# Expert stage: the smallest group's units between the largest group's, with high and low tokens side by side as one stationary operand

### Which function is being tuned?

```python
def _hier_moe(h, rg_w, rg_b, re_w, re_b, w_gate, w_up, w_down):
    ...
    g_val, g_idx = lax.top_k(jax.nn.softmax(g_logits, axis=-1), 1)
    ...
    e_val, e_idx = lax.top_k(jax.nn.softmax(e_logits, axis=-1), TOP_K)
    e_val = e_val / jnp.sum(e_val, axis=-1, keepdims=True)
    weights = g_val[:, None] * e_val
    ...
    for e in range(N_EXPERTS):
        act = jax.nn.silu(hf @ w_gate[e]) * (hf @ w_up[e])      # 1024 x 512 each
        out = out + combine[:, e:e + 1] * (act @ w_down[e])     # 512 x 1024
```

### What does the change do?

The smallest group (`SMALL`) no longer has a stage of its own: in the new stream a slot of the largest group and a slot of the smallest alternate. The smallest group has room for 64 tokens instead of 128; their high parts (64 columns) and low parts (64 columns) form one stationary operand, so two products (by high weights, by low weights) replace three, and the two halves of the result's rows are added afterwards by ScalarE and VectorE. (The low-by-low product is then computed as well.) The output rows of both groups are no longer collected in PSUM over the experts: VectorE adds six 128x512 banks for each expert into a sum in SBUF. All three windows of both groups are put back together in the stage of the next group.

```diff
-WINDOWS = ((0, 1), (2,), (3,), (4,))
+WINDOWS = ((0, 1), (2,), (3,))
+SMALL, HALF = 3, P // 2
-STREAM = [(0, 0), (1, 0), (0, 1), (2, 0), (1, 1), (0, 2), (2, 1), (1, 2), (0, 3), (1, 3), (2, 2), (2, 3)]
+STREAM = [(n, k, e) for e in range(GE) for k in range(3) for n in (0, SMALL)]
+STREAM += [(n, k, e) for n in range(1, LAST + 1) for k, e in (
+    (0, 0), (1, 0), (0, 1), (2, 0), (1, 1), (0, 2), (2, 1), (1, 2), (0, 3), (1, 3), (2, 2), (2, 3))]
...
+GATHER_SMALL_AT = (0, 0, 0, 1)
+GATHER_REST_AT = [(SMALL, 0, 0, PER_SLOT - 1), (0, 1, 0, 0)]
+WEIGHTS_AT = (0, 1, 0, 1)
+PUT_BACK_AT = [(1, 0, 1, 1), (2, 1, 0, 1)]
...
+        silu_after = experts_at(0, 0, end, UNITS)
+        activate_after = [experts_at(0, 1, end, UNITS - 1 + t) for t in range(TT)]
+        turned_after = [experts_at(0, 1, end, UNITS + 1 + t) for t in range(TT)]
+        small_gate_after, small_up_after = (experts_at(SMALL, k, end, UNITS) for k in range(2))
+        small_turned_after = experts_at(SMALL, 1, end, UNITS + 2)
+        rows_after = {FIRST_UNIT[0, 2, e] + end + UNITS + 2 + i: (e, i) for e in range(GE) for i in range(6)}
...
# TensorE
+            def small_products(k, e, q):
+                u = unit_index(SMALL, k, e, q)
+                pe.wait_ge(unit_split.sem, u + 1)
+                for half in range(2):
+                    w_hi, w_lo = (w[:, u % UNITS, half * 512:(half + 1) * 512] for w in (unit_hi, unit_lo))
+                    if k < 2:
+                        i = 2 * q + half
+                        rows, dst, first, last_ = g_pair[:, i, :], bank(("GU"[k], SMALL, e)), i == 0, i == KT - 1
+                    else:
+                        rows, dst, first, last_ = act_pair[:, q, :], bank(("y", SMALL, e, half)), q == 0, q == FT - 1
+                    pe.matmul(dst[:, :], rows, w_hi, start=first, stop=False)
+                    ins = pe.matmul(dst[:, :], rows, w_lo, start=False, stop=last_)
+                ins.then_inc(units_free, 1)
...
+                    if (n, k, e, q) == GATHER_SMALL_AT:
+                        gather(("gC",), range(KT), SORTED, HALF)
+                    if (n, k, e, q) in GATHER_REST_AT:
+                        for i in range(2):
+                            j = 2 * GATHER_REST_AT.index((n, k, e, q)) + i
+                            gather(("gB", j), (2 * j, 2 * j + 1), 2 * P, 2 * P)
...
# VectorE
+            def small_gate_sum(e):
+                dve.wait_ge(small_part.sem, 2 * e + 1)
+                ps = bank(("G", SMALL, e))
+                drains(V.tensor_tensor(small_gate[0:HALF, :], small_gate[0:HALF, :], ps[0:HALF, :], ALU.add), ("G", SMALL, e))
+            def small_activate(e):
+                dve.wait_ge(small_part.sem, 2 * e + 2)
+                ps = bank(("U", SMALL, e))
+                drain_step(V.tensor_tensor(small_up[0:HALF, :], small_up[0:HALF, :], ps[0:HALF, :], ALU.add), ("U", SMALL, e))
+                dve.wait_ge(small_silu.sem, e + 1)
+                small_act.fire(V.scalar_tensor_tensor(small_up[0:HALF, :], small_gate[0:HALF, :],
+                                                      cw_s[0:HALF, SORTED // P, e:e + 1], small_up[0:HALF, :],
+                                                      ALU.mult, ALU.mult))
+            def sum_rows(e, i):
+                slot, hf = i // 2, i % 2
+                key = ("y", 0, e, slot, hf) if slot < TT else ("y", SMALL, e, hf)
+                ps = wait_filled(dve, key)
+                r = y_sum[:, slot, hf * 512:(hf + 1) * 512]
+                if e == 0:
+                    ins = V.tensor_copy(r, ps[:, :])
+                else:
+                    wait_drained(dve, key[:2] + (e - 1,) + key[3:])
+                    ins = V.tensor_tensor(r, r, ps[:, :], ALU.add)
+                drains(ins, key)
...
+            for j in range(STREAM_UNITS):
+                if j in outputs1_before:
+                    take_outputs(1)
+                split_unit(j)
...
+                for tile in range(TT):
+                    if j in activate_after[tile]:
+                        activate(0, activate_after[tile][j], tile)
+                    if j in turned_after[tile]:
+                        split_act(0, turned_after[tile][j], tile)
+                if j in small_gate_after:
+                    small_gate_sum(small_gate_after[j])
+                if j in small_up_after:
+                    small_activate(small_up_after[j])
+                if j in small_turned_after:
+                    small_split_act(small_turned_after[j])
+                if j in rows_after:
+                    sum_rows(*rows_after[j])
...
# ScalarE
+            def small_half(k, e):
+                ps = wait_filled(act, ("GU"[k], SMALL, e))
+                small_part.fire(run((small_gate, small_up)[k][0:HALF, :], ps[HALF:P, :]))
```

More of the change, by code:

```diff
@@ L263, in psum_plan @@
     job(("row",), (5,))
[L264 to L283, removed]
@@ L284, in psum_plan @@
-    return plan, order, by_units, before
-def y_bank(n, tile, half):
-    return (2 + half if tile == 0 else half) if n == 0 else 6 + half
+    for n, k, e in STREAM:
+        for q in range(PER_SLOT):
+            for key, b in claimed_at(n, k, e, q):
+                by = {"G": PER_SLOT, "U": PER_SLOT, "y": PER_SLOT if n in (0, SMALL) else None}.get(key[0])
+                if key[0] == "y" and by is None:
+                    job(key, (b,), before + FIRST_UNIT[n, 2, GE - 1] + PER_SLOT)
+                elif key[0] in "GUy":
+                    job(key, (b,), before + FIRST_UNIT[n, k, e] + PER_SLOT)
+                else:
+                    job(key, (b,))
+            if (n, k, e, q) == GATHER_SMALL_AT:
+                job(("gC",), (4,))
+            if (n, k, e, q) in GATHER_REST_AT:
+                for i in range(2):
+                    job(("gB", 2 * GATHER_REST_AT.index((n, k, e, q)) + i), (6 + i,))
+            if (n, k, e, q) == WEIGHTS_AT:
+                job(("cw",), (1,))
+            if (n, k, e, q) == PUT_BACK_AT[0]:
+                for i in range(4):
+                    job(("acc", i // 2, i % 2), (i,))
@@ new lines, in psum_plan, with claimed_at @@
+    return plan, order, by_units, before
+GATHER_SMALL_AT = (0, 0, 0, 1)
+GATHER_REST_AT = [(SMALL, 0, 0, PER_SLOT - 1), (0, 1, 0, 0)]
+WEIGHTS_AT = (0, 1, 0, 1)
+PUT_BACK_AT = [(1, 0, 1, 1), (2, 1, 0, 1)]
+def claimed_at(n, k, e, q):
+    sets = [(2, 3), (4, 5), (6, 7)]
+    gates, ups, turned = (sets[(2 * e + i) % 3] for i in range(3))
+    if n == 0:
+        if q == 0:
+            return ([(("G", 0, e, t), gates[t]) for t in range(TT)] if k == 0 else
+                    [(("U", 0, e, t), ups[t]) for t in range(TT)] if k == 1 else
+                    [(("y", 0, e, t, half), (gates, ups)[half][t]) for t in range(TT) for half in range(2)])
+        return [(("aT", SMALL, e), turned[0])] if (k, q) == (2, 2) else []
+    if n == SMALL:
+        if q == 0:
+            return [(("GU"[k], SMALL, e), k)] if k < 2 else [(("y", SMALL, e, half), half) for half in range(2)]
+        return [(("aT", 0, e, q - 2), turned[q - 2])] if k == 1 and q >= 2 else []
+    if q == 0:
+        return ([(("GU"[k], n, e, 0), 6 + k)] if k < 2 else
+                [(("y", n, 0, half), 4 + half) for half in range(2)] if e == 0 else [])
+    late = act_turned_at(k, e) if q == PER_SLOT - 1 else None
+    return [] if late is None else [(("aT", n, late, 0), 7)]
@@ L393, in build @@
         ex = shaped(ex_f, 2, NH, T)
-        small = Region(sb("small_vectors", 806), 806)
+        small = Region(sb("small_vectors", 810), 810)
         stat = small.take(4, TT)
@@ L416, in build @@
         among = small.take(GROUPS, GROUPS)
-        cw_s = small.take(SORTED // P, GE)
+        cw_s = small.take(SORTED // P + 1, GE)
         slot_of = small.take(TT)
@@ L562, in build @@
         weighted = Signal("combine_weights_made")
+        small_part, small_silu, small_act = (Signal(n) for n in ("small_half_moved", "small_gate_silu", "small_act_made"))
+        small_high = Signal("small_act_high_made")
+        y_low = Signal("expert_rows_low_made")
         block = ctx.enter_context(nc.Block())
@@ L651, in acts_before, with y_slots, experts_at @@
             return sum(GE * len(w) for w in WINDOWS[:n]) + len(WINDOWS[n]) * e + tile
[L653 to L664, removed]
+        def y_slots(n):
+            return ((0, 0), (1, 1), (SORTED // P, 2)) if n == 0 else ((WINDOWS[n][0], n - 1),)
+        def experts_at(n, k, q, later, experts=range(GE)):
+            return {FIRST_UNIT[n, k, e] + q + later: e for e in experts}
+        end = PER_SLOT - 1
+        rest = range(1, LAST + 1)
+        silu_after = experts_at(0, 0, end, UNITS)
[4 more added lines that the diff above has]
+        rows_after = {FIRST_UNIT[0, 2, e] + end + UNITS + 2 + i: (e, i) for e in range(GE) for i in range(6)}
+        silu1_after = {j: (n, e) for n in rest for j, e in experts_at(n, 0, end, UNITS).items()}
+        activate1_after = {j: (n, e) for n in rest for j, e in experts_at(n, 1, end, UNITS).items()}
```

(159 more changed lines are left out.)

130 lines of the change are left out of this document (58 added, 72 removed).

### Where does the old version spend its time?

The page is one execution under the profiler, slowest core; times in us unless marked ns, Lnnn a source line. Parts: engine busy times, 40 slices in busy tenths (PEclk is TensorE's granted clock), DMA queues, the critical chain, the costliest instruction groups (busy, mean ns, idle before and its releaser), DMA issues.

```text
span 913.1 us, 11300 instructions
## 1 busy us (share of the span) xinstructions
PE 833.1 (91%) x4384; PEld 663.5 (73%) x4384; DVE 560.5 (61%) x884; ACT 456.6 (50%) x738; POOL 66.4 (7%) x112
## 2 busy tenths in 40 slices
PE   4999989899998989889997699999999999999993
PEld 3677877677697859677743688888777767777772
DVE  3173775437476468833416664545567988988896
ACT  2235664224655555533402244344356777777773
POOL 1214021012303000111000000000000000000000
PEclk9999989899997989987789799999999999999998
DMA  9652243445405245061101642455458998998961
GB/s 310 169 194 93 93 146 48 139 141 185 160 26 184 60 172 184 1 228 49 47 0 46 276 173 104 184 184 184 184 191 295 350 345 309 364 356 304 358 259 46
DMA packets 54932, 163.07 MB, mean 179 GB/s; under 512 B 10080, under 2 KB 22624, under 8 KB 50784
## 3 DMA queue, kind: packets, MB, share of 16 engines
q1 hardware_dynamic: 45264, 156.09, 47.1%
q10 hardware_dynamic: 9456, 5.74, 2.9%
q0 software_dynamic: 160, 0.52, 0.1%
HBM read 161.30 MB, written 1.05 MB: 178 GB/s over the span
## 4 chain that ended last, share of the span: by engine, by line
PE 82%; DVE 8%; ACT 4%; DMA 3%; issue 3%; ACTq 0%; DVEq 0%
PE bank L728 14%; PE bank L1131 12%; PE bank L1133 12%; PE bank L1132 12%; PE bank L751 4%; PE bank L753 3%; PE bank L752 3%; PE bank L1070 3%; PE bank L784 3%; DMA weight_ring<-in_w_in 2%; PE bank L1112 2%; DVE unit_low L1249 2%; PE bank L939 2%; PE bank L940 2%; PE bank L941 2%
## 5 line engine op out<-in xcount | busy, mean ns | idle before, releaser
L1249 DVE TENSOR_TENSOR unit_low<-weight_ring,unit_high 128x1024 fp32r<-128x1024 f32 x256 | 309.8, 1225 | 133.8 <-ACT unit_high L1782 130.5
L1782 ACT ACTIVATE unit_high<-weight_ring 128x1024 fp32r<-128x1024 f32 x256 | 268.9, 1063 | 184.1 <-PE bank L1133 123.1
L1131 PE MATMUL bank<-unit_high,sorted_high 128*128 128x512 f32 x320 | 130.0, 406 | 5.5 <-DVE unit_low L1249 5.4
L1132 PE MATMUL bank<-unit_low,sorted_high 128*128 128x512 f32 x320 | 127.1, 397 | 0.0
L1133 PE MATMUL bank<-unit_high,sorted_low 128*128 128x512 f32 x320 | 126.9, 397 | 0.0
L728 PE MATMUL bank<-weight_ring,normed_T 128*128 128x296 f32 (+4 forms) x320 | 99.0, 470 | 0.8 <-DVE normed_T L1245 0.8
L751 PE MATMUL bank<-tokens_high,unit_high 128*128 128x256 f32 x320 | 92.2, 288 | 0.0
L752 PE MATMUL bank<-tokens_low,unit_high 128*128 128x256 f32 x320 | 89.7, 280 | 0.0
L753 PE MATMUL bank<-tokens_high,unit_low 128*128 128x256 f32 x320 | 89.7, 280 | 0.0
L728 PEld LDWEIGHTS bank<-weight_ring,normed_T 128*128 128x128 f32 x320 | 63.2, 200 | 32.2 <-issue 17.8
L1131 PEld LDWEIGHTS bank<-unit_high,sorted_high 128*128 128x128 f32 x320 | 60.9, 190 | 24.9 <-issue 5.7
(11 more groups left out here) (262 smaller groups left out, 1134.3 us busy)
## 6 DMA issues: line engine op xcount, KB each, us to landing
weight_ring<-in_w_gate SPq DMA_DIRECT2D x16, 2048.0 KB, 7.7
weight_ring<-in_w_up SPq DMA_DIRECT2D x16, 2048.0 KB, 7.8
weight_ring<-in_w_down SPq DMA_DIRECT2D x16, 2048.0 KB, 7.9
weight_ring<-in_w_in SPq DMA_DIRECT2D x12, 2048.0 KB, 8.5
weight_ring<-in_w_out SPq DMA_DIRECT2D x6, 2048.0 KB, 7.8
weight_ring<-in_w_in SPq DMA_DIRECT2D x4, 1536.0 KB, 10.2
weight_ring<-in_w_in SPq DMA_DIRECT2D x4, 1024.0 KB, 7.2
weight_ring<-in_w_in SPq DMA_DIRECT2D x2, 1184.0 KB, 8.0
```

The source lines that it names most:

```text
L1131: pe.matmul(dst[:, :], t_hi, w_hi, start=first, stop=False)
L1132: pe.matmul(dst[:, :], t_hi, w_lo, start=False, stop=False)
L1249: return V.tensor_tensor(out_, whole, high.bitcast(F32), ALU.subtract)
L1782: return nc.scalar.activation(out_, in_, func, **kw)
```

### How long did it take before?

| | |
|---|---|
| time, median of 3 runs | 909.88 us (909.3 to 910.27) |
| profiled execution: its time, its span | 914.85 us, 913.1 us |
| TensorE (PE) busy | 833.1 us, 91% |
| weight load (PEld) busy | 663.5 us, 73% |
| VectorE (DVE) busy | 560.5 us, 61% |
| ScalarE (ACT) busy | 456.6 us, 50% |
| mean granted TensorE clock | 0.947 of full speed |
| HBM read over the span | 161.30 MB, 178 GB/s |

### Faster or slower?

The kernel now needs 1.2% more time.

The changed kernel takes 923.52 us (median of 4 runs, 919.43 to 926.70) against 910.08 us for the kernel before in the same comparison: a ratio of 1.0125, 95% interval 1.0088 to 1.0163. It is slower and clear of the noise. (The ratios here are taken over all runs; the two medians by themselves are 1.5% apart.) Of the 13.4 us some go with TensorE's clock: the changed kernel's four runs had mean granted clocks of 0.941 to 0.951, and runs of one kernel are 0.7 to 1.0 us longer for each 0.001 of clock lost (919.43 us at 0.951 and 926.7 at 0.941 here; 908.93 at 0.953 and 918.21 at 0.944 for the kernel before, in the comparison of the experiments). At a clock of 0.951 the changed kernel took 919.43 us, and ten runs of the kernel before, in that comparison, 908.8 to 911.9 us. So about 9 us are left at the same clock, by a single run of the changed kernel.

A forecast was written before the change was run, and what follows sets the result against it. It took TensorE as the bound in the largest group's stage, with VectorE's and ScalarE's splitting pacing small slots. A 27 us saving minus 17 us of losses gave a 10 us gain: 900 us, range 889 to 909.

The forecast's parts named there:

- the smallest group's own stage beyond its products: Smallest group's 75 us stage goes; 43 us of matmuls, about 2 us of transposes stay; 27 us gain if TensorE never waited.
- the next group: Stage after the combined one: no cost booked for it; joints between stages were expected to go.
- start of the stage: Gather in two widths, and router's VectorE work meeting small units at the stage's start: perhaps 2 us more.
- Products: Small units on TensorE: 4 matmuls instead of 6, so 96 of the 512-column matmuls go, about 21 us saved.
- Pace of the small slots: 12 small slots: TensorE waits for splits, 1.3 us each, about 2.5 us in gate and up slots; 15 to 18 us in all.
- Row sums: VectorE's 24 additions of output rows, near 0.7 us each, about 17 us, mostly fall into large units' slack.
- The other side: Small slots at VectorE's and ScalarE's pace, 6.9 us or more instead of 5.5, plus 5 us at start: about 916 us; slower 0.09.

### Why was the prediction wrong?

The prediction was a gain of 10 us, to 900 us; the kernel became 13.4 us slower, 923.52 us, of which about 9 us at equal clock. In the traced pair the expert stage became 6.3 us longer. A slot is one weight of 2 MB, split and multiplied in four units; a small slot is one of the smallest group (16 products), a large one of the largest (48), and they now alternate. The main cause: what the change saved, 22.3 us of products and 7.1 us more of the smallest group's own stage, was spent in two places, waits of TensorE in the small slots (20.0 us) and a longer start of the stage (9.9 us); on top the next group became 5.3 us longer. Both main costs were tested by leaving work out. With 8 instead of 32 matmuls in the extra gather (the matmuls that sort the smallest group's tokens) the first slot fell by 8.2 us; with half of each small unit split the small slots fell by 8.9 us; with both the kernel took 906.47 us, where the kernel before, run beside it, took 911.87.

The sum of the traced pair, in us:

| term | forecast | measured |
|---|---|---|
| 96 products fewer, 0.232 each | -21 | -22.3 |
| the smallest group's own stage beyond its products (73.90 less 288 x 0.232) | -6 | -7.1 |
| the next group (82.05 less 76.74) | 0 | +5.3 |
| waits in the 12 small slots | +15 to 18 | +20.0 |
| start of the stage | +2 | +9.9 |
| the rest: the other large slots 0.3 to 0.8 us longer each, less a wait of 2.3 us and 1.7 us of half clock late in the largest group before | 0 | +0.5 |
| sum | -10 | +6.3 |

- **The sums of the prediction.** They do not hold by its own numbers. The stage of 75 us less 43 us of products and 2 us of transposes is 30, not 27. Waits of 15 to 18 us and 2 us at the start are 17 to 20 us, of which only the low end went into the gain of 10. And 2.5 us in each of the eight gate and up slots with 1.3 in each of the four down slots are 25 us; 15 to 18 comes out only with the 2.5 us counted once at most. The mean small slot of 5.5 us that it names where it weighs the other side is 1.9 us over 3.6, and twelve times that are 23 us. Measured was a mean of 5.65 us.

- **Products.** That 96 of 288 products go and that each is worth its distance to the next was right: the small slots hold 16 products 0.232 us apart wherever TensorE doesn't wait.

- **Pace of the small slots: right mechanism, total too low.** The step said that ScalarE and VectorE with three buffers cannot feed four small units in 3.6 us, and put the loss at 1.3 us in a slot and about 2.5 us in gate and up slots. Measured: 1.2 in a down slot, 2.0 and 2.6 in a gate and an up slot, on 3.72 us. So the prices of a slot were good, and their total was not: four times the three is 23.2 us, less 0.8 us an expert for transposes that stood in the largest group's slots before, 20.0 us. It is the way through a buffer that counts: 2.6 us after the last large unit has left its buffer, ScalarE and VectorE have the next unit ready in it, and the two units ready by then last 1.86 us. The averages hide it: over the stage VectorE is busy 154.38 of 227.19 us and ScalarE 119.09. With half the splitting for small units the small slots fell by 8.9 us in all; the wait then moved to the first large unit behind them. That the extra loss of gate and up slots comes from the SiLUs and activations between the units was not tested by itself.

- **Row sums.** That the additions would fall into slack was right in the combined stage: with 18 of the 24 cut from 512 to 8 columns it took 227.38 us instead of 227.19. In the next group it was wrong: there the last expert's additions cost 2.0 us.

- **Start of the stage: the step that failed most.** It allowed 2 us, without a working, for the gather in two widths and for the router's work. The cost is 9.9 us: the first large slot takes 6.2 us longer (22.84 against 16.64), the first small one 5.1 longer than a later one (10.78 against 5.72), the first up slot 0.3, less 1.7 us that half clock cost the kernel before in its third slot. By cause, 7.7 of the 9.9 us are 32 more gather matmuls of 0.24 us; 1.2 are a longer wait in the first small slot, read from the trace, behind a table load of 1.28 us on ScalarE that stands ahead of the SiLUs; about 1.0 is left, most of it stretches at half clock. A gather matmul does not cost by its columns: 64 cost the same 0.24 us as 384, so splitting the gather in two widths made 64 matmuls of 32 and paid for each. What it goes with is the load of the stationary operand, which took 336 ns (its values lie 8 elements apart) where one of a product took 187; that the stride makes the load long was not tested. With 8 instead of 32 in the extra part, the first slot took 14.62 us instead of 22.84: 5.8 us by the count, the rest by TensorE's clock, which had stood at half (0.50 of full speed, 1.2 of 2.4 GHz) during and after that gather. In the three traces with all 32 matmuls the clock was at half behind them, in the two with eight it was not; but half clock also occurs elsewhere, in other slots of those two as well, so that this gather lowers it isn't shown.

  On strided reads the Trainium skill, page "SBUF — State Buffer", section "Door 1: The DMA port swizzle", says that SBUF is read in 16-byte lines and that an access which moves on to a new line pays, so that four fp32 values is as far as one strides for free. The trace agrees in direction: the stationary operand here has 32 bytes between its values, and its load takes 336 ns against 187.

  In the page "TensorE: Matmul & The Clock Gate", section "Back-to-back issue gap", the Trainium skill says that the spacing of load and matmul pairs is set by both. The trace agrees: 0.24 us a pair whatever the columns up to 384 where the loads take 336 ns, 0.11 us for transposes of 128 columns whose loads take 140 ns.

- **The next group: put at nothing, was a loss.** The prediction took the smallest group's whole stage away, with its joint, and booked nothing for the next group. The smallest group's 8 matmuls that put rows back only moved there (24 instead of 16, 1.9 us); the last expert's row sums lie there too (2.0 us came back when they were cut). For the remaining 1.4 us the trace has waits of TensorE of 0.60, 0.71 and 0.55 us, each behind the rounding of one of three windows of rows; no run took that away, so this part is argued, not shown.

- **The other side.** The strongest way to a slower kernel was put as small slots of 6.9 us, with every row addition in their path, and 5 us at the start, 916 us. The direction was met, by another way: small slots of 4.9 to 6.3 us that the additions did not lengthen, and twice the loss at the start.

What stays open is why the changed kernel's four runs had a lower clock (0.941 to 0.951) than most of the 25 of the kernel before (0.944 to 0.953); the 10 runs with both edits had 0.945 to 0.957.

### What carries over to other kernels?

Interleaving thin work with thick work helped here only as far as the buffers between the engines held the thin stretch's time: compare the thin units that are ready (1.86 us here) with the whole way of one unit through the other engines (2.6 us), not the engines' busy shares. A matmul with few columns need not be cheaper than one with many: the gather's took 0.24 us with 64 columns and with 384, so a gather cut in two widths was paid twice. Count the matmuls, and read the duration of their weight loads from the trace where the operand is strided. When a stage is taken out, list what of it moves to the neighbours before booking its time as gain. And add up a forecast's own prices slot by slot: here they gave 25 us where 15 to 18 were booked.

### What did the runs show of the hardware?

A weight load whose values lie 8 fp32 elements apart took 336 ns, a contiguous one 187 ns, and one of a transpose 140 ns. The gather's matmuls, behind loads of 336 ns, lay 0.24 us apart with 64, 256 and 384 columns alike, and at a granted clock of 0.50 as at 1.00, while products of 512 columns went from 0.232 to 0.43 us. TensorE's granted clock went with the time of one and the same kernel: the kernel before took 908.8 to 918.2 us over 25 runs at mean clocks of 0.953 to 0.944. ScalarE's table load took 1.28 us.
